# Decoder-step kernel: new tokens moved into the cache chunks, closing chain moved into the last chunk, merge made contiguous, start of two stages reordered

## What was changed

In `attend`:
- The `edges` entries are gone. For half B the first new key of each slot's row is a 257th column of `c_kT` (written by DVE in `queries`); only chunk 7 (`FRESH`) reads it, as 257 score columns, with `bias_new` added on DVE. Its probability column is spread over four columns by `spread_new`, transposed along with the chunk's probabilities (1147), and multiplied with the new values in four narrow products (1166). For half A the four new tokens are loaded into the window chunk's eighth slot, and the mask table covers them.
- Chunk 0 and the window chunk copy their product and mass instead of adding them to a running value.
- `cache_values` of chunk c-1 now stands just ahead of `cache_scores` of chunk c. In the last chunk its own `cache_values` follows too, and the closing chain (1172, 1176, 1183, 1191) is put between the eight key transposes of the next sample's first chunk.
- `PACE` has new costs, and the first six prompt steps get no decode entries (`LEAD`). The first loads on SP stand in another order, the constants are loaded by SP after them and no more by ACT, and POOL's first value loads wait for the second half chunk of keys.
- The class-wise products (1063) and the coefficient spreads (1077) write their bank in steps of four floats, so that it stands token by token. `merge` has three contiguous passes instead of four, two of them in steps of four; the copy of the second coefficient bank goes to ACT (`copy_coefs`).

In `mlp`: half B of the first block lands in a buffer of its own (`y[1]`), so both halves are loaded at once. `begin` does the half-A chunks of column groups 0 and 1 first, then one chain for all four heads in a compact form (one root, one reciprocal, a spread by 16 matmuls with broadcast identity columns, 1957), then the half-B chunks of both groups. In every block the split of the down weights of group 1 stands later, on DVE behind six additions of group 0.

```diff
-        for n in range(ND + 1):
-            decode += [edge] * 7 + (chunk * NC if n < ND else [])
-        ratio, spent, k, due, counts = sum(decode) / sum(prompt), 0.0, 0, 0.0, []
-        for cost in prompt:
-            due += cost * ratio
+        for n in range(ND):
+            for c in range(NC):
+                decode += chunk(c)
+        ratio, spent, k, due, counts = sum(decode) / sum(prompt[LEAD:]), 0.0, 0, 0.0, []
+        for at, cost in enumerate(prompt):
+            due += cost * ratio if at >= LEAD else 0.0
...
-        kT = sb("c_kT", [P, NP, CH * P])
+        kT = sb("c_kT", [P, NP, SL, SW + 1])
...
-                    eng.dma_start(dst[:, 3, :], rows[1920:2048]).then_inc(landed, 16)
+                    eng.dma_start(dst[0:TD, 3, :], io[src[2]][n, WIN - TD:WIN, :]).then_inc(landed, 16)
...
                 pool.wait_ge(table_in, 16)
+                pool.wait_ge(ck_in[1], half_landed(1, HK))
...
-                    at = slice(u % OT * P, (u % OT + 1) * P)
+                    if by_class(u):
+                        out_of = lambda h: o_ps[h, :].rearrange("p (n r) -> p r n", r=4)[:, u % 4, :]
+                    else:
+                        out_of = lambda h: o_ps[h, u % OT * P:(u % OT + 1) * P]
...
+                    if c == FRESH:
+                        for j in range(SL):
+                            ins = nc.tensor.matmul(co_ps[ROWS * j:ROWS * (j + 1), :], pT_new[:, ROWS * j:ROWS * (j + 1)],
+                                                   v_new[:], start=False, stop=True)
...
                 def decode():
                     yield from turn_cache((0, 0), range(EV))
-                    for n in range(ND + 1):
-                        yield from edges(n)
-                        for c in range(NC if n < ND else 0):
+                    for n in range(ND):
+                        for c in range(NC):
+                            closing = c == NC - 1
+                            if c:
+                                cache_values(n, c - 1)
                             cache_scores(n, c)
                             yield
-                            yield from turn_cache(chunk_after(n, c), range(0, 2))
+                            yield from turn_cache(chunk_after(n, c), range(0, 1))
+                            if closing:
+                                turn_max(n)
+                            yield from turn_cache(chunk_after(n, c), range(1, 2))
                             turn_prob(n, c)
+                            if closing:
+                                spread_max(n)
                             yield
                             yield from turn_cache(chunk_after(n, c), range(2, 4))
-                            cache_values(n, c)
+                            if closing:
+                                sum_slots(n)
+                                cache_values(n, c)
                             yield
-                            yield from turn_cache(chunk_after(n, c), range(4, EV))
+                            yield from turn_cache(chunk_after(n, c), range(4, 6))
+                            if closing:
+                                mix_slots(n)
+                            yield from turn_cache(chunk_after(n, c), range(6, EV))
...
-                    nc.vector.tensor_tensor(by_tile, by_tile, turn[n % TURNS][:].rearrange(
-                        "p (r t j) -> p r t j", t=4, r=4), ALU.mult).then_inc(copied[1], 1)
+                    nc.vector.tensor_tensor(o_near[:], o_near[:], turn[n % TURNS][:], ALU.mult).then_inc(copied[1], 1)
...
                             if g == 0:
                                 token_scale(b)
-                            rows_lo(b, g)
+                            if g != 1:
+                                rows_lo(b, g)
...
                             if g:
                                 add(b, g - 1, c)
+                            if g == 1 and c == KC - 3:
+                                rows_lo(b, 1)
```

More of the change, by code:

```diff
@@ L485, in attend @@
     AHEAD = 3
+    LEAD = 6
     def scored(u):
@@ L1645, in decode @@
+                            yield from copy_keys(chunk_after(n, c), range(1, 2))
+                            if closing:
+                                falls(n)
+                            if n == 0 and c == 1:
+                                signs()
                             yield
                             yield from copy_keys(chunk_after(n, c), range(2, 4))
-                            add(n, c)
+                            if closing:
+                                weighted(n)
+                                add(n, c)
+                                own_heads(n)
@@ L1648, in decode @@
                             yield
-                            yield from copy_keys(chunk_after(n, c), range(4, EV))
+                            yield from copy_keys(chunk_after(n, c), range(4, 5))
+                            if closing:
+                                shares(n)
+                                if n + 1 < ND:
+                                    queries(n + 1)
+                            yield from copy_keys(chunk_after(n, c), range(5, 6))
+                            if closing:
+                                keep_mix(n)
@@ L1651, in _ @@
+                            yield from copy_keys(chunk_after(n, c), range(6, EV))
                 together(prompt(), decode())
@@ L1761, in load_mix @@
                 def load_mix(b, half):
-                    if half:
+                    if half and b:
                         sp.wait_ge(mix_ready, b * KC + NP)
@@ L1856, in _, with columns @@
             def _(pe):
-                def columns(n, a_hi, a_lo, ready=None):
+                def columns(n, a_hi, a_lo, ready=None, chunks=range(KC)):
                     pe.wait_ge(up_lo_ready, n + 1)
-                    for c in range(KC):
+                    for c in chunks:
                         if ready is not None:
@@ L1936, in _ @@
+                begin()
                 for b in range(NB):
-                    for c in range(KC):
+                    for c in range(0 if b else 2, KC):
                         turn_x(b, c)
@@ L2292, in decode_constants @@
     pos = np.stack([16 * (g * 32 + key // TD) + key % TD for g in range(3)]
-                   + [1536 + g * P + key for g in range(4)] + [np.full(P, 2 * WIN)])
+                   + [1536 + g * P + key for g in range(4)] + [np.where(key < TD, WIN + key, 2 * WIN)])
     pos = pos.reshape(SL, 2 * P)[slot]
-    win = log_reads(np.where(pos < WIN, WIN + t[:, None] - pos, -1))
-    ago = t[:, None] - np.arange(TD)[None, :]
-    new = np.stack([log_reads(ago), np.where(ago >= 0, 0, NEG).astype(np.float32)], 1)
+    win = log_reads(np.where(pos < WIN + TD, WIN + t[:, None] - pos, -1))
+    new = np.where(t >= slot, 0, NEG)[:, None]
     col = np.arange(GW)
```

542 lines of the change are left out of this document (268 added, 274 removed).

## What the kernel has to compute

```python
qa, ka, va, qb, kb, vb = project_qkv(rmsnorm(x, norm_attn), w_in, pos)
# half A: three dilated windows (128,1), (512,4), (2048,16), merged by their softmax masses
oa = combine_branches([dilated_branch(qa, ka, va, w, d) for w, d in DILATED_BRANCHES])
# half B: difference of two softmaxes, then a norm per head
ob = diff_head_norm(diff_attention(qb, kb, vb, lam), subln_gain, lambda_init)
h = x + concat(oa, ob) @ w_out
y = rmsnorm(h + square(relu(rmsnorm(h) @ w_up)) @ w_down)
# samples: the same with keys = [cache, new tokens]; new token k is seen by new token t if k <= t;
# 8192 cached positions in 64 pages for half B, the last 2048 positions for half A
```

## The kernel as it stood

| | us |
|---|---|
| time, three runs: median (lowest to highest) | 3934.76 (3932.07 to 3936.62) |
| time of the profiled execution | 3939.87 |
| its span, first to last instruction | 3938.2 |
| `project` | 0 to 644 |
| `attend` | 646 to 2185 |
| `mlp` | 2187 to 3938 |

### One profiled run, no edit

How to read it: one execution, slowest core, us unless ns; L and a number is a source line. 1 busy time by engine, 2 the same in 40 slices (tenths; PEclk the granted TensorE clock), 3 DMA queues, 4 the chain that set the end, 5 groups by cost and what they waited for, 6 DMA issues and landing times. The chain is left out here.

```text
span 3938.2 us, 69144 instructions
## 1 busy us (share of the span) xinstructions
PE 3692.4 (94%) x24074; PEld 3139.5 (80%) x24074; DVE 2352.8 (60%) x5030; ACT 1571.3 (40%) x3057; POOL 359.6 (9%) x676
## 2 busy tenths in 40 slices
PE   8999997899999889898988699999999999999998
PEld 7887885566666666666665599999999999999998
DVE  5445442455555565666666566766767666676665
ACT  3223222444444444444444344344434434444433
POOL 0000000121212122121212000000000000000000
PEclk9999998898999899899999899999999999999999
DMA  5344335786868677676766465456546546554643
GB/s 169 109 129 148 107 110 176 221 275 201 289 214 257 215 231 236 215 272 220 266 213 214 109 196 171 140 174 189 164 126 201 164 140 193 178 165 134 191 150 95
DMA packets 530931, 725.24 MB, mean 184 GB/s; under 512 B 47001, under 2 KB 356505, under 8 KB 529338
## 3 DMA queue, kind: packets, MB, share of 16 engines
q1 hardware_dynamic: 479769, 501.98, 41.4%
q0 software_dynamic: 49408, 218.15, 16.2%
q10 hardware_dynamic: 1440, 1.08, 0.1%
HBM read 653.30 MB, written 134.61 MB: 200 GB/s over the span
## 5 line engine op out<-in xcount | busy, mean ns | idle before, releaser
L2188 DVE TENSOR_TENSOR d_y<-d_y,d_dps 128x416 f32<-128x416 f32 x640 | 372.3, 586 | 246.5 <-PE d_dps L1853 246.5
L1851 PE MATMUL d_dps<-d_u_hi,d_down_hi 128*128 128x416 f32 x1280 | 459.3, 359 | 11.4 <-DVE d_y L2188 11.4
L1853 PE MATMUL d_dps<-d_u_hi,d_down_lo 128*128 128x416 f32 x1280 | 453.8, 355 | 0.0
L1853 PE MATMUL d_ups<-d_h_hi,d_up_lo 128*128 128x416 f32 x1280 | 452.4, 353 | 0.0
L1851 PE MATMUL d_ups<-d_h_hi,d_up_hi 128*128 128x416 f32 x1280 | 450.5, 352 | 0.0
L1852 PE MATMUL d_dps<-d_u_lo,d_down_hi 128*128 128x416 f32 x1280 | 449.1, 351 | 0.0
L1852 PE MATMUL d_ups<-d_h_lo,d_up_hi 128*128 128x416 f32 x1280 | 447.2, 349 | 0.0
L770 POOL DMA_DIRECT2D c_v<-in_v_cache x512 | 276.0, 539 | 938.3 <-issue 938.3
L1113 PE MATMUL turn<-ident,c_k 128*128 128x128 f32 x2304 | 321.4, 281 | 42.6 <-DMA c_k<-in_k_cache 15.9
L1113 PEld LDWEIGHTS turn<-ident,c_k 128*128 128x128 f32 x2304 | 255.8, 143 | 110.5 <-issue 51.5
L417 PE MATMUL a_zps<-a_w_hi,a_xT_hi 128*128 128x512 f32 (+1 forms) x816 | 327.3, 401 | 2.3 <-DVE a_xT_lo L314 2.3
(11 more groups left out here) (214 smaller groups left out, 6933.4 us busy)
## 6 DMA issues: line engine op xcount, KB each, us to landing
c_v<-in_v_cache POOLq DMA_DIRECT2D x512, 256.0 KB, 5.3
c_k<-in_k_cache SPq DMA_DIRECT2D x512, 256.0 KB, 4.6
d_up_raw<-in_w_up SPq DMA_DIRECT2D x160, 512.0 KB, 4.3
d_down_raw<-in_w_down SPq DMA_DIRECT2D x80, 1024.0 KB, 5.7
out_ka_win<-in_ka_state POOLq DMA_DIRECT2D x32, 832.0 KB, 4.9
out_va_win<-in_va_state POOLq DMA_DIRECT2D x32, 832.0 KB, 5.2
d_up_raw<-in_w_out SPq DMA_DIRECT2D x40, 512.0 KB, 4.0
a_x<-in_x_prompt SPq DMA_DIRECT2D x32, 512.0 KB, 4.4
```

Source lines behind the costliest of these rows:

```text
L1851: nc.tensor.matmul(dst, w_hi, x_hi, start=first, stop=False)
L1853: return nc.tensor.matmul(dst, w_lo, x_hi, start=False, stop=last)
L2188: nc.vector.tensor_tensor(part, part, d_ps[k % DB][:, 0:W], ALU.add).then_inc(d_used, 1)
```

## Forecast, written ahead of the run

PE, busy 94% of the span, was taken as the bound, with sample boundaries slow rather than idle. Terms -87 - 9 - 20 - 14 = -130 us, from the 3934.8 us median, gave 3805 us, range 3778 to 3865.

## Measured

The edit saved 3.7% of the run time.

The changed kernel takes **3788.97 us** (median of 4 runs, 3780.23 to 3797.27) against 3935.69 us before: a ratio of 0.9628, 95% interval 0.9605 to 0.9651. The forecast was 3805 us with a range of 3778 to 3865. The gain is 147 us, not 130, and its parts are not those of the sum. The profiled execution is the longest of the four: span 3795.6 us, time 3797.27.

The account below looks back on a forecast made before the run.

Parts of the forecast that it names:

- Sample boundaries: In `attend` from 720 us: less work, done at the between-boundary rate 0.90, less 10 us new waits: -87 us (-100 to -50).
- The value product of a chunk one chunk later costs nothing on PE: In `attend`'s chunks: same instructions, further from the exponential they need; put at 0 us.
- The second mis-sized term: At the sample boundaries: removed less added full-clock PE work, net 3.2 us each, 22 us over seven boundaries.
- Strided writes: Class-wise products and spreads in `attend` writing in steps of four floats: 0 us on PE, a slower write staying hidden.
- Start of `attend`: First scores in `attend`: the 13.1 us key wait goes, `near` lands 4 to 6 us earlier; -9 us (-16 to 0).
- Start of `mlp`: First block of `mlp`: both halves loaded at once, one root and reciprocal; -20 us (-25 to -10).
- Down weights: Group 1 in `mlp`: later split removes PE's 11.4 us of addition waits and half clock behind; -14 us (-17 to -3).
- A: Rival, first half of `attend`: strided writes cost PE a second column time, +63 us, 3868 us; chance 0.12.
- D: Rival, first half of `attend`: strided writes more than double, slower than before; at 4 times 3994 us; chance 0.03.
- B: Rival, sample boundaries: the clock still falls at each, all 58 us lost again, 3863 us; chance 0.12.
- C: Rival, closing chunks: a wait of 5 us in each of eight samples, 40 us, 3845 us; chance 0.09.
- E: Rival, `attend`: work moves but the stage keeps its length, within 0.2% of 3935 us; chance 0.02.

Follow-up runs that it names:

- the form rows of the experiment: Changed kernel with class products, spreads and merge written as before, so PE writes its bank contiguously: 3791.7 us, ratio 0.9630; 640 instructions take 49.1 us either way.
- kernel with near first: Changed kernel with the store of the first near masses issued before SP loads the third block, their reload before the fourth: 3778.3 us, ratio 0.9599.
- kernel with the chain in one place: Changed kernel with each sample's closing chain in a row at one place of its last chunk, no instruction added: 3819.6 us, ratio 0.9690.
- kernel with wider steps: Kernel before the change, with each step of the block between samples planned at 3.0 us instead of 1.0: 3931.8 us, ratio 0.9993.
- in one gap: Changed kernel with seven empty planned steps of 3.0 us ahead of every sample but the first, so prompt work runs alone: 3848.9 us, ratio 0.9767.

## Review

### Why the prediction was right and wrong

**Sample boundaries, -87 forecast, -109 measured** (119.6 less the 10.6 of the start). The -109 is all that `attend` gained behind its start, and kernels with an equal stage ended it up to 9 us earlier still. The reading held that a boundary was slow rather than idle: of 120 us, 47 came from the clock, and 43 of them at the boundaries. The rate held as a number, 1208.9 us of work in 1340 us or 0.902 where 0.90 was taken from the earlier trace rows, but as a mean of 0.91 between the closings and 0.82 in them. The 10 us taken off for new waits in the closing chunks, 1.5 us in each, did come: the chain's waits are 12.0 us in eight samples, where the block of the kernel before had 26 us (its lines L1169 to L1216).

The term that failed was put at nothing: "The value product of a chunk one chunk later costs nothing on PE". It costs nothing, but the place in front of the scores had a wait to cover. PE's waits there fell from 38.8 to 3.1 us, more than the whole fall of its idle time, while the new key waits and others took a part of it back. All three kernels with the old order have 38 to 39 us of these waits, and all eleven with the new order at most 9. No run moved the value product back alone, and `PACE` changed with it, so which of the two did it is argued and not shown. The second mis-sized term is work: 39 us went where 22 were counted, and 3 more for the opening of the first sample; I can't place the other 14.

What the experiments add is that no one feature of the block explains it. The narrow products cost their work (16 us for eight samples' worth, 15 to 22 us of time), a chain with nothing between its steps 31 us, a gap of some 20 us in the chunks 52 to 60 us without a single instruction more. These prices were measured on the changed kernel one by one; that they add up to the block's cost wasn't tested.

**Strided writes, 0 forecast, 0 measured**, by the form rows of the experiment. The argument that carried it was that a 128-column product takes 0.86 ns a column where `mlp` shows 0.46, so that a slower write would stay hidden. (Its 0.055 us an instruction is the step from start to start, with the last one's length taken off the 1.09 us; divided plainly, 16 in 1.09 us are 0.068 us.) Whether it is slower and hidden, or not slower, no run here tells: none had wide products with strided writes. The Trainium skill, "PSUM — Partial Sum Buffer", section "Specifications (TRN2)", says that any non-contiguous access slows matmuls significantly. The measurement disagrees for the time of these fp32 products of 128 columns: 283 ns in the mean either way.

**Start of `attend`, -9 forecast, some -11 measured, by another way.** The step that failed was "`near` lands 4 to 6 us earlier". SP issued its store 4.4 us earlier, as worked out, but the store took 6.1 us to land instead of 3.7, in a stretch full of key and value loads, and the reload came at 703.2 instead of 705.2 us. DVE was released 2.2 us earlier, not 4 to 6. The rest came, as far as the timelines tell, because seven tiles and the first key turns were already done when PE was released. The prediction did say that PE would only come earlier to a wait that SP's queue sets; what it gave no number for is its size, 22 us, more than the 13.1 us that were removed. The kernel with near first shows that this wait was worth 11 us.

**Start of `mlp`, -20 forecast, -20 measured.** The second group was to be done by 2213 to 2220 us, 26 to 33 us after the first transfer; it was added at 29.2. Of the parts only the order of the loads was tested, 5 us.

**Down weights, -14 forecast, -3 measured** (23 for the stage less 20), 1 to 3 by the length of `mlp` in the kernel that undoes it, and nothing by its ratio. The failing step was "I expect all but a rest of 0.4 us in the first block to go". What took its place is the mechanism given for the low end: one landing buffer, asked for again only after the late split, at 2154.6 us, so ACT waits for it until 2159.6 and the additions of the next group come late. The wait moved by one group, and only the clock behind it was won. The row to look at would have been the transfer's 5 us against the time to the next cast.

**The rivals.** A and D are excluded. B is there in part: 12 of the 55 us that the clock cost at the boundaries remain; the 20 us between them were there before. C did not come with its 5 us in each closing chunk, but SP's queue gave 17 us of key waits elsewhere, where the chunks now follow each other faster: 253 GB/s against 235 from 720 us on. E is excluded.

The sum fell 13 us short in the profiles and 16 in the medians. That it came so close is in part luck: 22 us too little for the boundaries and 2 for the start stand against 11 too much for the down weights, and within the boundary term a gain was left out that is larger than the error.

### What to carry to other kernels

A block of short dependent steps cost in three currencies here: its own work, the waits, and a low clock for 10 us and more behind some of them. Putting single steps between wide work of the same stream made the last two smaller (31 us by the kernel with the chain in one place). Leaving a gap did not, since the stream that pauses also stops asking for its data. A wait that is spread over many places, here over 32 of a stage's chunk scores and mostly 0.8 us long, is easily read as part of the normal pace: list the waits by line before putting a reordering at nothing. When a wait is moved off an operation by moving a split or copy later, look at the buffer that it frees: with one landing buffer, the wait comes back one round later.

### What the runs showed of the hardware

With the chain in one place, the clock stood at 0.50 for 10 us behind three waits of 0.6 to 1.1 us within 3.5 us. In the kernel with wider steps it stood at 0.50 for 30 us from the second of two waits of 1.4 and 0.4 us on, with prompt products and narrow steps under way and PE busy throughout. Prompt products alone ran at 0.50 in one gap, 12 us and more behind a wait of 1.0 us, and at 1.00 in another, 14 us and more behind a wait of 1.7 us; what decides between the two, these runs don't tell. Sixteen instructions of four columns more in each sample changed the clock's loss by nothing that can be told from the spread of 22 to 31 us. The length of one stage in four kernels that don't change it differed mostly by the clock's loss. PE's writes of 128-column products in steps of four floats took as long as contiguous ones (283 ns each; the spreads 280 against 282). A store of 8 KB that DVE's next step depends on took 3.7 us to land in one kernel and 6.1 us in the other.
